# Dense tiles that go through the two token halves to and fro

**Trace summary.** The page is one execution under the profiler, slowest core; times in us unless marked ns, Lnnn a source line. Parts: engine busy times, 40 slices in busy tenths (PEclk is TensorE's granted clock), DMA queues, the critical chain, the costliest instruction groups (busy, mean ns, idle before and its releaser), DMA issues. The chain is left out here.

```text
span 2410.5 us, 44172 instructions
## 1 busy us (share of the span) xinstructions
PE 2358.1 (98%) x18814; PEld 2287.3 (95%) x18814; DVE 1479.1 (61%) x1998; ACT 850.8 (35%) x1259; POOL 600.6 (25%) x450
## 2 busy tenths in 40 slices
PE   8999999999999999999999999999989999999997
PEld 8999999987799999999999999999967999999997
DVE  6574755787545574845656658457865457657466
ACT  4332323435533332323333323234366233223231
POOL 0331503101131422404305123040021415023043
PEclk9999999999999999999999999999999999999999
DMA  4222232211012222233221322332110222223221
GB/s 158 70 100 84 79 121 96 80 62 50 1 62 79 79 97 96 71 100 102 81 79 70 106 87 86 102 105 71 63 32 1 86 75 77 97 78 107 87 88 66
DMA packets 60306, 194.53 MB, mean 81 GB/s; under 512 B 9137, under 2 KB 13489, under 8 KB 60153
## 3 DMA queue, kind: packets, MB, share of 16 engines
q1 hardware_dynamic: 58864, 190.12, 23.7%
q10 hardware_dynamic: 1296, 2.38, 0.3%
HBM read 188.59 MB, written 3.88 MB: 80 GB/s over the span
## 5 line engine op out<-in xcount | busy, mean ns | idle before, releaser
L1730 PE MATMUL ps<-xg_hi,w_hi 128*128 128x288 f32 x3616 | 779.1, 297 | 12.7 <-DVE w_lo L1013 11.0
L1730 PE MATMUL ps<-xg_hi,w_lo 128*128 128x288 f32 x3616 | 774.3, 296 | 0.0
L1730 PE MATMUL ps<-xg_lo,w_hi 128*128 128x288 f32 x3616 | 774.1, 296 | 0.0
L1730 PEld LDWEIGHTS ps<-xg_hi,w_hi 128*128 128x128 f32 x3616 | 582.8, 189 | 16.7 <-DVE w_lo L1013 11.0
L1730 PEld LDWEIGHTS ps<-xg_lo,w_hi 128*128 128x128 f32 x3616 | 583.2, 189 | 0.0
L1730 PEld LDWEIGHTS ps<-xg_hi,w_lo 128*128 128x128 f32 x3616 | 582.9, 189 | 0.0
L1013 DVE TENSOR_TENSOR w_lo<-w_raw,w_hi 128x1024 fp32r<-128x1024 f32 x280 | 356.7, 1275 | 199.8 <-ACT w_hi L703 199.5
L703 ACT ACTIVATE w_hi<-w_raw 128x1024 fp32r<-128x1024 f32 x280 | 292.9, 1047 | 148.9 <-PE ps L1730 67.4
L1752 PE MATMUL ps<-ops_hi,w_hi 128*128 128x288 f32 x896 | 264.8, 296 | 0.0
L1752 PE MATMUL ps<-ops_lo,w_hi 128*128 128x288 f32 x896 | 264.4, 295 | 0.0
L1752 PE MATMUL ps<-ops_hi,w_lo 128*128 128x288 f32 x896 | 263.4, 294 | 0.0
(11 more groups left out here) (249 smaller groups left out, 2595.2 us busy)
## 6 DMA issues: line engine op xcount, KB each, us to landing
w_raw<-w_all SPq DMA_DIRECT2D x280, 512.0 KB, 3.3
raw_s<-w_all SPq DMA_DIRECT2D x64, 512.0 KB, 4.1
h<-x_t ACTq DMA_DIRECT2D x8, 288.0 KB, 7.6
y_t<-y SPq DMA_DIRECT2D x16, 144.0 KB, 1.9
uq_w<-uq SPq DMA_DIRECT2D x2, 768.0 KB, 5.2
p_raw<-p_t SPq DMA_DIRECT2D x2, 576.0 KB, 5.1
ukv_w<-ukv SPq DMA_DIRECT2D x2, 384.0 KB
ckv<-ckv_c SPq DMA_DIRECT2D x2, 256.0 KB, 5.2
```

Of the source, the lines that this page charges most:

```text
L1730: ins = pe.matmul(ps[:, bank(u) + c, 0:HALF], w, m[:, k, c * HALF:(c + 1) * HALF], start=(k == kts[0] and i == 0), stop=(k == kts[-1] and ...
```

**Timings so far.**

| | before |
|---|---|
| median of 3 runs | 2412.47 us (2408.83 to 2415.25) |
| the profiled execution's own time | 2412.24 us |
| its span in the trace | 2410.5 us |
| TensorE matmul (PE) busy | 2358.1 us |
| TensorE weight load (PEld) busy | 2287.3 us |
| VectorE (DVE) busy | 1479.1 us |
| ScalarE (ACT) busy | 850.8 us |
| granted TensorE clock, mean | 0.997 of full |

**Computes.**

```python
def swiglu(u, w_up, w_down):
    gate, val = jnp.split(u @ w_up, 2, axis=-1)
    return (jax.nn.silu(gate) * val) @ w_down

def layer_forward(x, p_i, pos, past, w, lb):
    h = x + 0.5 * swiglu(rmsnorm(x, w['ffn1_norm']), w['ffn1_up'], w['ffn1_down'])
    a = rmsnorm(h, w['mix_norm']) @ w['w_in']
    ...
    h = h + jnp.concatenate([o_mla, o_swa, o_hg], axis=-1) @ w['w_out']
    h = h + 0.5 * swiglu(rmsnorm(h, w['ffn2_norm']), w['ffn2_up'], w['ffn2_down'])
    gate = jax.nn.sigmoid(rmsnorm(h, w['ple_norm']) @ w['ple_gate'])
    h = h + gate * (p_i @ w['ple_proj'])
```

**Change tried.**

`dense` counts the pairs of operands. For an even one it goes through the halves first, second, as before; for an odd one second, first. The same matmuls are made, with the same operands and the same banks. `down_pair` and all else is unchanged.

```diff
                 s = n % W_SLOTS
+                turn = 0
                 for k in kts:
 ...
                     for i, (w, m) in enumerate(((wh, src_hi), (wh, src_lo), (wl, src_hi))):
-                        for c in range(2):
+                        for c in ((0, 1), (1, 0))[turn % 2]:
                             ins = pe.matmul(ps[:, bank(u) + c, 0:HALF], w, m[:, k, c * HALF:(c + 1) * HALF],
                                             start=(k == kts[0] and i == 0), stop=(k == kts[-1] and i == 2))
+                        turn += 1
                 return ins
```

**Predicted.** The prediction took TensorE to bound the kernel, with only the interval between dense matmuls able to change the time. About 3 us saved was its estimate from the banks; it forecast 2409 us, range 2388 to 2424 us.

**Outcome.** New time over old: 1.0022, so close to no change.

| | before | after |
|---|---|---|
| median of 20 runs | 2413.4 us (2405.62 to 2415.41) | 2417.73 us (2415.97 to 2419.4) |
| profiled execution's own time | 2412.24 us | 2419.4 us |
| its span in the trace | 2410.5 us | 2417.6 us |
| dense, first to last matmul of its stretches | 1728.2 us | 1735.6 us |
| down_pair, in the same way | 357.0 us | 356.9 us |

The change makes the kernel 0.22% slower: the ratio is 1.0022, with a 95% interval of 1.0016 to 1.0028. A ratio is that of the mean times, here 5.2 us apart; the medians are 4.3 us apart. The last two lines of the table are summed from the start times of the matmul records: intervals from a matmul of the line to the next of the same line.

A forecast was written before the change was run, and what follows sets the result against it.

The forecast's parts named there:

- TensorE bounds the kernel: Whole kernel: TensorE is busy for 2358.1 of 2410.5 us and waits for next to nothing before a dense matmul.
- the most likely outcome named: Whole kernel: a time within 0.3% of before, chance 0.50; faster by more had 0.31, slower by more 0.19.
- what moves is the bank that neighbours hit: Dense: before, each matmul goes to the other bank than the one ahead; after, about half follow one into the same bank.
- its saving of 0.25 ns a matmul: Dense: half of the 0.5 ns difference from down_pair, times 12,960 reordered matmuls, about 3 us saved.
- The comparison with down_pair: Down_pair stays in one bank for twelve matmuls at 132.0 ns, dense takes 132.5, so banks cost nothing large.
- The faster stretch: One dense stretch runs at 129.4 ns; something small and unnamed is worth 3 ns a matmul and could go either way.
- The strongest way to the slower side: Dense: staying in a bank loses the faster pace, or costs about 1 ns per reordered matmul, 13 us, ending at 2425 us.

**Why the prediction was wrong.**

**The cause.** A matmul's pace here depends on where its 288 moving columns, the activations it reads, start, and on the order in which different starts follow each other. The first token half starts at a multiple of 256 bytes in its tile, the second 128 bytes past one. Going through them first, second or to and fro mixes the two kinds of matmul in a different order, and TensorE settles into a different repeating pattern: before, 133.3 ns a matmul in most stretches and 130.0 in one; after, 133.3 in some and 134.3 in the others. In the two traces that is 7.4 us more in dense, and the whole program has 7.1 us more (the medians of twenty runs differ by 4.3 us). The proof is in three measurements: with only the PSUM banks to and fro the time was that of before (ratio 0.9999, 0.9989 to 1.0009); with only the columns to and fro all of the loss was there (1.0039, 1.0026 to 1.0053); and with the second half's start moved 128 bytes back, so that both halves start alike, first, second and to and fro took the same 2395.4 and 2395.0 us.

**What held.** TensorE bounds the kernel, and the time changes only with the interval between dense matmuls: the busy time grew by 7.5 us and no wait was added. The size was small, as said: 7.4 us over 12,960 reordered matmuls is 0.57 ns each. The measured 2417.73 us lies in the predicted range of 2388 to 2424 us, and the most likely outcome named, a change within 0.3%, is what came; but a range of 36 us holds a change of 4 us in either direction, and the forecast, 2409 us, went the wrong way. So that the time lies in the range does not speak for the mechanism.

**The step that failed: "what moves is the bank that neighbours hit".** The change moves two things, the order of the banks that are written and the order of the columns that are read. The prediction looked only at the first, which is worth nothing (ratio 0.9999 by itself), and never at the second, which is all (1.0039 by itself). So its saving of 0.25 ns a matmul, about 3 us, came out as a loss: 0.57 ns a matmul in the traces, 4.3 us by the medians.

**The comparison with down_pair.** The loop `down_pair`, which the change leaves alone, stays in one bank for twelve matmuls. The prediction read 132.0 ns for it and 132.5 ns for dense, by dividing windows by their counts, and took half of the difference for what the banks are worth. A window's count has about two matmuls too many; by start times, without the stops, it is 132.2 against 133.3 ns, so the difference that it read as 0.5 ns was 1.1. And down_pair differs in more than its banks: it reads other tiles, whose rows are 288 columns or 1,152 bytes long, so that every other row starts 128 bytes past a multiple of 256 from its tile's start, and the two kinds of start take turns every three matmuls and not every one. With dense made to finish one half ahead of the other, so that it stays in a bank like down_pair, its second half still went at 133.3 ns and its first at 131.7.

**The faster stretch.** The prediction saw that one dense stretch ran at 129.4 ns by its window (130.0 by start times), said that something small and unnamed was worth 3 ns, and took it as able to go either way. This was the mechanism: not noise around one pace, but one of a few patterns. With the columns read first, second the traces show 130.0 and 133.3 ns, with the columns to and fro 133.3 and 134.3 ns and in no long stretch 130.0. The strongest way to the slower side that it named, that staying in a bank loses the faster pace, had the right effect for 3.3 us, by luck: the bank has no part in it, since with only the banks to and fro the stretch kept its 130.0 ns. That other stretches also go slower than the usual 133.3 ns, for another 3.3 us, wasn't foreseen.

**The spread was a sign.** The kernel before ran from 2405.62 to 2415.41 us over 20 runs. Its two traces differ by one more stretch of 768 matmuls at 130.0 ns, 2.5 us, and by 3.7 us in their spans. With both halves starting alike five runs lay within 0.83 us. How far the patterns make up the whole spread was not measured, as only profiled runs show theirs.

**What stays open.** How the start of the columns slows a matmul inside TensorE or SBUF wasn't measured. The two paces alone don't give the patterns: half of the matmuls at 131.7 and half at 133.3 ns would be 132.5 ns in any order, but taking turns they go at 130.0, 133.3 or 134.3, so the order has an effect of its own that nothing here explains. Starts 1,152 and 1,024 bytes apart were tried, no others; that the step that matters is 256 bytes is argued from the row length of 2,304 bytes (nine times 256) and not shown, and no trace has the addresses of the tiles themselves. In the runs with the second half moved it shares 32 columns with the first; the run with one half ahead of the other, which shares none, shows the same 131.7 ns against 133.3. What picks the pattern at the start of a stretch is open too: in the three traces with the columns read first, second (two of the kernel before, one with only the banks to and fro) the stretch at 877 us was always at 130.0 ns, the one at 161 us in one of them.

**What to carry to other kernels.**

When matmuls run back to back, look at where their moving columns start: here 128 bytes in the offset of the second half set the pace of 12,960 matmuls, and with both halves starting alike the kernel took 12.0 us less by the medians (2395.4 for 2407.4 us), and dense about 18 us less by the traces (1710.4 for 1728.2 us). That run measures the pace and is no kernel to use, since its second half sums other tokens; a layout that gives both halves such a start was not tried. Before reasoning about an order, write down everything that it moves, the reads as well as the writes, and don't take a price from another loop that differs in several of them. Where a kernel's runs spread by 0.4%, count matmuls by stretch in the trace: where they show a few fixed paces in place of one, as here, look for a repeating pattern, which a mean over the kernel hides. Take a pace from start times: a window's count divided into its length gave 132.5 ns here for 133.3.

**What was not expected of the hardware.**

- At a granted clock of 1.00, with a weight load for every matmul of 288 columns, TensorE went not at one pace but at a few exact ones, repeats of 2, 4 or 20 matmuls: 130.0, 131.7, 133.3 and 134.3 ns. The same program took different ones in different executions (the stretch at 161 us went at 133.3 and at 130.0 ns).
- The Trainium skill, "TensorE: Matmul & The Clock Gate", section "Wait — 56ns, not 53.3ns?", gives N ÷ 2.4 GHz + about 2.5 ns from start to start for warm matmuls, an estimate of 122.5 ns for 288 columns. That is for matmuls back to back; with a weight load ahead of each, as here, the best pace in this case's traces is 130.0 ns.
- The start of the moving operand matters for the pace: 131.7 ns where it is a multiple of 256 bytes from its tile's start and 133.3 ns at 128 bytes past one, in the same tile with the same weights. Taking turns, the two went at 130.0, 133.3 or 134.3 ns.
